# Sixteen early tiles in four places, and the one-hot matrices of block 1 made by three engines

## The edit

Early tiles use all four tile places (`EARLY_RING = 4`): the first two are loaded as before, the others after the last dot product, and tiles 0 to 3 for the second pass are loaded into the places as early tiles 12 to 15 are used. Of the batches of block 1, VectorE now makes n % 2 == 0 in place 0, GpSimd n % 4 == 1 in place 1 (eight small operations a batch, between its gathers), and ScalarE n % 4 == 3 as before, with its work cut into shorter parts between evictions. VectorE adds three rows per four batches where it added two, so 25 instead of 17 rows before and among the batches.

```diff
--- before.py
+++ after.py
@@ -73,7 +73,7 @@
 U_ROWS, V_ROWS = GROUPS * TOPK, GROUPS * TOPK
 AHEAD = 40
 EARLY = 16
-EARLY_RING = 2
+EARLY_RING = 4
 DIAGS = 4
 ADDED = list(range(AHEAD, V_ROWS))
 SUMS = list(range(AHEAD))
@@ -291,10 +291,6 @@
 
         def pair(j):
             return PS[:, 2 * (j % 2):2 * (j % 2) + 2, :]
-
-        def by_dve(n):
-
-            return n - n // 4 + (0 if n % 4 == 3 else 1)
 
         def landing(p):
 
@@ -428,7 +424,8 @@
         picks_turned = signal("picks_turned", NB)
         picks_taken = signal("picks_taken", NB)
         hot0_ready = signal("hot0_ready", NHOT)
-        hot1_ready = signal("hot1_ready", NHOT - NHOT // 4)
+        hot1_ready = signal("hot1_ready", NHOT // 2)
+        hot_pool_ready = signal("hot_pool_ready", NHOT // 4)
         hot_act_ready = signal("hot_act_ready", NHOT // 4)
         built = signal("built", 2 * NHOT)
         evicted = signal("evicted", 2 * NHOT)
@@ -552,12 +549,10 @@
                     stop_until(sp, "sp", query_done.sem, query_done.upto(l, before[-1] + 1 if before else 3 if name in ("hi0", "lo0") else 4))
                     load_query(j)
                 stop_until(sp, "sp", query_done.sem, query_done.upto(l, QPIECES))
-                for i in range(EARLY_RING):
+                for i in range(2):
                     load_early(i)
                 stop_until(sp, "sp", dotted.sem, dotted.upto(l, 2))
-                for i in range(EARLY_RING, TILES):
-                    load_tile(i)
-                for i in range(EARLY_RING, EARLY):
+                for i in range(2, EARLY):
                     load_early(i)
                 for i in range(EARLY_RING):
                     load_tile(i)
@@ -958,11 +953,13 @@
                         pe.wait_ge(hot0_ready.sem, hot0_ready.upto(l, n + 1))
                     elif n % 4 == 3:
                         pe.wait_ge(hot_act_ready.sem, hot_act_ready.upto(l, n // 4 + 1))
+                    elif n % 4 == 1:
+                        pe.wait_ge(hot_pool_ready.sem, hot_pool_ready.upto(l, n // 4 + 1))
                     else:
-                        pe.wait_ge(hot1_ready.sem, hot1_ready.upto(l, by_dve(n)))
+                        pe.wait_ge(hot1_ready.sem, hot1_ready.upto(l, n // 2 + 1))
                     if m >= 2:
                         pe.wait_ge(evicted.sem, evicted.upto(l, m - 1))
-                    w = hot[:, n % 2] if b == 0 else hot_act if n % 4 == 3 else hot[:, (by_dve(n) - 1) % 2]
+                    w = hot_act if b == 1 and n % 4 == 3 else hot[:, n % 2]
                     for u in range(BATCH):
                         mm = pe.matmul(PS[:, 6 + n % 2, u * NKEYS:(u + 1) * NKEYS], w[:, 0, u, :], w[:, 1, u, :],
                                        start=True, stop=True)
@@ -1367,19 +1364,20 @@
                         a = act.activation(hot[:, n % 2, 1, u, :], hot[:, n % 2, 1, u, :], ACT.Copy, scale=turned_picks[:, 0, t:t + 1])
                     a.then_inc(hot0_ready.sem, 1)
 
-                def hot_distance(n):
-
-                    for w, source in ((0, 2), (1, 1)):
-                        for u in range(BATCH):
-                            t = BATCH * n + u
-                            act.activation(hot_act[:, w, u, :], const("iota"), ACT.Abs, bias=turned_picks[:, source, t:t + 1], scale=-1.0)
+                def hot_distance(n, parts):
+
+                    for w, u in parts:
+                        t = BATCH * n + u
+                        act.activation(hot_act[:, w, u, :], const("iota"), ACT.Abs, bias=turned_picks[:, 2 - w, t:t + 1], scale=-1.0)
                     act.drain()
 
+                def hot_match(n, w):
+
+                    act.activation(hot_act[:, w], hot_act[:, w], ACT.Relu, bias=1.0, scale=-1.0)
+                    act.drain()
+
                 def hot_values(n):
 
-                    both = hot_act.rearrange("p w u n -> p (w u n)")
-                    act.activation(both, both, ACT.Relu, bias=1.0, scale=-1.0)
-                    act.drain()
                     for u in range(BATCH):
                         t = BATCH * n + u
                         a = act.activation(hot_act[:, 1, u, :], hot_act[:, 1, u, :], ACT.Copy, scale=turned_picks[:, 0, t:t + 1])
@@ -1430,13 +1428,20 @@
                 gelu(1)
                 take_picks(1)
                 act.drain()
-                hot_distance(3)
+                pairs = [(w, u) for w in range(2) for u in range(BATCH)]
+                hot_distance(3, pairs)
+                hot_match(3, 0)
+                hot_match(3, 1)
                 hot_values(3)
                 for n in range(NHOT):
                     evict(1, n)
                     if n % 4 == 3 and n + 4 < NHOT:
-                        hot_distance(n + 4)
+                        hot_distance(n + 4, pairs[:5])
+                    if n % 4 == 0 and n > 3:
+                        hot_distance(n + 3, pairs[5:])
+                        hot_match(n + 3, 0)
                     if n % 4 == 1 and n > 4:
+                        hot_match(n + 2, 1)
                         hot_values(n + 2)
                 act.activation(rms[:], ones[:, 0:NB], ACT.Sqrt)
                 if l + 1 < DEPTH:
@@ -1505,6 +1510,16 @@
                                             in_offset=bass.IndirectOffsetOnAxis(ap=idx[:, b, k:k + 1], axis=0)
                                             ).then_inc(v_loaded[r % VRING].sem, 16)
 
+                def make_hot(n):
+
+                    pool.wait_ge(built.sem, built.upto(l, NHOT + (n - 3 if n > 1 else 0)))
+                    for u in range(BATCH):
+                        t = BATCH * n + u
+                        pool.tensor_scalar(hot[:, 1, 0, u, :], const("iota"), turned_picks[:, 2, t:t + 1], None, ALU.is_equal)
+                        p = pool.tensor_scalar(hot[:, 1, 1, u, :], const("iota"), turned_picks[:, 1, t:t + 1], turned_picks[:, 0, t:t + 1],
+                                               ALU.is_equal, ALU.mult)
+                    p.then_inc(hot_pool_ready.sem, 1)
+
                 def rows_issued(r):
 
                     if r % TOPK == (14 if r < TOPK else 13) and r // TOPK < GROUPS - 1:
@@ -1524,6 +1539,12 @@
                         ahead += 1
                 for r in range(ahead, V_ROWS):
                     fetch_v(r)
+                    if r == AHEAD + VRING - 1:
+                        pool.wait_ge(picks_taken.sem, picks_taken.upto(l, 2))
+                        make_hot(1)
+                    m = r - AHEAD - VRING
+                    if m > 0 and m % 3 == 1 and m // 3 + 1 < NHOT // 4:
+                        make_hot(4 * (m // 3 + 1) + 1)
 
 
         @block.vector
@@ -2189,9 +2210,8 @@
 
                 def make_hot(n):
 
-                    place = (by_dve(n) - 1) % 2
-                    before = [m for m in range(n) if m % 4 < 3]
-                    dve.wait_ge(built.sem, built.upto(l, NHOT + (before[-2] + 1 if len(before) > 1 else 0)))
+                    place = 0
+                    dve.wait_ge(built.sem, built.upto(l, NHOT + (n - 1 if n > 0 else 0)))
                     ts = slice(BATCH * n, BATCH * (n + 1))
                     dve.tensor_tensor(hot[:, place, 0], bc(const("iota").unsqueeze(1), [P, BATCH, NKEYS]),
                                       bc(turned_picks[:, 2, ts].unsqueeze(2), [P, BATCH, NKEYS]), ALU.is_equal)
@@ -2244,14 +2264,14 @@
                 add_row(ADDED[0])
                 dve.wait_ge(picks_taken.sem, picks_taken.upto(l, 2))
                 for n in range(NHOT):
+                    if n % 2 == 0:
+                        make_hot(n)
                     if n % 4 < 3:
-                        make_hot(n)
-                    if n % 2 == 1:
-                        add_row(ADDED[1 + n // 2])
+                        add_row(ADDED[1 + 3 * (n // 4) + n % 4])
                 dve.wait_ge(v_summed.sem, v_summed.upto(l, SUMMED))
                 dve.tensor_tensor(xs[:, 0, DENSE:D], xs[:, 0, DENSE:D], bank(4, 2), ALU.add)
                 dve.drain()
-                for r in range(ADDED[17], V_ROWS):
+                for r in range(ADDED[25], V_ROWS):
                     add_row(r)
                 if l + 1 < DEPTH:
                     split_piece(l + 1, 0)
```

## The program it belongs to

```
pre = jnp.einsum('td,thkd->thk', xb, expert_u[ib])
act = jax.nn.gelu(pre.astype(jnp.float32), approximate=False) * gb
return jnp.einsum('thk,thkd->td', act.astype(xb.dtype), expert_v[ib])
```

## Baseline

| | |
|---|---|
| median of 3 runs | 3369.89 us (3367.35 to 3373.53) |
| profiled execution, its own time | 3370.55 us, span 3368.8 us |
| busy: TensorE, VectorE, ScalarE, GpSimd | 74%, 78%, 28%, 36% of the span |
| chain of work that ended last | PE 48%, DVE 30%, DMA 12% |
| line 984 (dense products) in that chain | 24% |
| DMA rate, 1210 to 1240 us (batches of layer 0) | 270 GB/s |
| DMA rate, 1270 to 1302 us (block 1 alone, early tiles again) | 410 GB/s |
| DMA rate, 1350 to 1400 us (both blocks) | 409 GB/s, TensorE busy 50.00 of 50.00 us |
| last row add of layer 0 starts; TensorE's dense products end | 1663.0 us; 1673.0 us |

### Profiler output for the unedited kernel

The page is one execution under the profiler, slowest core; times in us unless marked ns, Lnnn a source line. Parts: engine busy times, 40 slices in busy tenths (PEclk is TensorE's granted clock), DMA queues, the critical chain, the costliest instruction groups (busy, mean ns, idle before and its releaser), DMA issues.

```text
span 3368.8 us, 30670 instructions
## 1 busy us (share of the span) xinstructions
PE 2492.0 (74%) x10079; PEld 1672.6 (50%) x10079; DVE 2620.1 (78%) x3499; ACT 931.4 (28%) x1812; POOL 1225.0 (36%) x1058
## 2 busy tenths in 40 slices
PE   7999987612555088999989999977025540899998
PEld 7888876501332053444489787865013310534443
DVE  5776599998988995666467865999988899856665
ACT  5455400004871060000044544000058700600000
POOL 0000043334444435777400000433344443357774
PEclk9999998855776589999999999988567765999999
DMA  5445699999999989999944455999999999899997
GB/s 190 166 150 176 212 365 407 406 373 360 419 419 418 398 286 410 410 405 409 354 140 174 138 199 184 398 410 408 370 365 419 419 419 395 291 410 407 404 409 302
DMA packets 281984, 1127.89 MB, mean 335 GB/s; under 512 B 28953, under 2 KB 41441, under 8 KB 215265
## 3 DMA queue, kind: packets, MB, share of 16 engines
q0 software_dynamic: 147456, 805.37, 59.4%
q1 hardware_dynamic: 134368, 320.56, 26.1%
HBM read 1123.74 MB, written 2.10 MB: 334 GB/s over the span
## 4 chain that ended last, share of the span: by engine, by line
PE 48%; DVE 30%; DMA 12%; DVEq 4%; issue 4%; ACT 1%; POOL 1%; ACTq 0%; SPq 0%; POOLq 0%
PE PS L984 24%; DVE work L2140 22%; PE PS L605 18%; DMA work<-in_peer_u_dram,idx 8%; DMA late<-in_peer_v_dram 3%; DVEq L2023 2%; PE PS L967 1%; DVE gain L2024 1%; DVEq L2098 1%; DVE gain L2025 1%; DVE gain L2084 1%; DVE gain L2027 1%; DVE work L2097 1%; DVE gain L2029 1%; PE PS L661 1%
## 5 line engine op out<-in xcount | busy, mean ns | idle before, releaser
L2140 DVE CUSTOM_DVE_ANT_0 work<-work,PS 128x2048 f32<-128x2048 f32 x496 | 1111.0, 2284 | 66.8 <-DMA work<-in_peer_u_dram,idx 52.2
L1484 POOL DMA_INDIRECT work<-in_peer_u_dram,idx x512 | 501.3, 979 | 1644.0 <-DVEq L2104 879.9
L1504 POOL DMA_INDIRECT late<-in_peer_v_dram,idx x344 | 459.4, 1336 | 257.8 <-DVEq L2210 154.8
L2209 DVE SCALAR_TENSOR_TENSOR xs<-late,pre,xs 128x1024 f32<-128x1024 f32 x288 | 369.6, 1283 | 210.3 <-DMA late<-in_peer_v_dram,idx 209.3
L951 PE MATMUL PS<-cst,pre 128*128 128x128 f32 x4 | 1.9, 477 | 419.3 <-DVEq L2188 419.3
L977 PE MATMUL PS<-late,work 128*128 128x512 f32 x224 | 180.1, 951 | 173.5 <-DMA late<-in_peer_v_dram,idx 172.5
L1504 POOL DMA_INDIRECT hn<-in_peer_v_dram,idx x168 | 225.8, 1344 | 139.7 <-DVEq L2210 92.5
L605 PE MATMUL PS<-hi,hT_hi 128*128 128x512 f32 (+1 forms) x704 | 274.4, 390 | 2.1 <-DVE lo L1608 2.1
L984 PE MATMUL PS<-late 128*128 128x512 f32 x576 | 272.0, 595 | 3.3 <-DMA late<-in_peer_v_dram 3.3
L605 PE MATMUL PS<-lo,hT_hi 128*128 128x512 f32 (+1 forms) x704 | 268.3, 381 | 0.0
L605 PE MATMUL PS<-hi,hT_lo 128*128 128x512 f32 (+1 forms) x704 | 268.3, 381 | 0.0
(11 more groups left out here) (336 smaller groups left out, 4580.8 us busy)
## 6 DMA issues: line engine op xcount, KB each, us to landing
late<-in_peer_v_dram SPq DMA_DIRECT2D x160, 512.0 KB, 6.8
hn<-in_peer_v_dram SPq DMA_DIRECT2D x128, 512.0 KB, 6.8
raw<-in_w_in_dram SPq DMA_DIRECT2D x40, 1024.0 KB, 4.8
gain<-in_w_in_dram SPq DMA_DIRECT2D x38, 1024.0 KB, 4.8
raw<-in_w_out_dram SPq DMA_DIRECT2D x16, 1024.0 KB, 5.2
gain<-in_w_out_dram SPq DMA_DIRECT2D x16, 1024.0 KB, 5.2
work<-in_peer_query_dram SPq DMA_DIRECT2D x16, 512.0 KB, 7.0
query_raw<-in_peer_query_dram SPq DMA_DIRECT2D x8, 1024.0 KB, 11.0
```

The costliest lines, as they stand in the source:

```text
L1484: pool.indirect_dma_start(out=urow[r % URING], out_offset=None, in_=experts, in_offset=bass.IndirectOffsetOnAxis(ap=idx[:, b, k:k + 1], ax ...
L1504: pool.indirect_dma_start(out=vrow[r % VRING], out_offset=None, in_=halves_v, in_offset=bass.IndirectOffsetOnAxis(ap=idx[:, b, k:k + 1], a ...
L2140: dve.tensor_tensor_reduce(u, u, h, 1.0, 0.0, ALU.mult, ALU.add, pre[:, b, r % PICKS:r % PICKS + 1]).then_inc(u_free.sem, 1)
L2209: dve.scalar_tensor_tensor(out=x, in0=vrow[r % VRING], scalar=pre[:, b, k:k + 1], in1=x, op0=ALU.mult, op1=ALU.add)
```

## Forecast, written ahead of the run

The prediction took TensorE to set the end after the last dot product, with VectorE pacing block 1's batches. Savings of 2 and 4 us made about 6 us per layer, 12 in all: 3359 us, range 3346 to 3378.

## Measured

New time over old: 1.0173, so slower.

The changed kernel takes 3430.94 us (median of 4 runs, 3429.69 to 3431.93) against 3369.2 us for the kernel before (the three runs above and one more): ratio 1.0173, 95% interval 1.0161 to 1.0185. It is about 62 us slower.

What follows compares the result with a forecast made beforehand.

Steps and rivals of the forecast that it cites:

- VectorE needs 7.55 us instead of 7.8 us for a round, and saves 2 us a layer: Batches of block 1: two hot batches and three row adds take VectorE 7.55 us, not 7.8; eight rounds save 2 us per layer.
- The four places give 4 us a layer: First 16 tiles for block 1 alone: tiles requested four uses ahead spare TensorE waits for DMA, estimated 4 us per layer.
- GpSimd's compares take 0.35 to 0.5 us, so its round is 7 to 8 us, just beside VectorE's: Batches of block 1: 128-column compares scaled from 1.27 us for 512 columns; eight plus three gathers make GpSimd's round 7 to 8 us.
- The strongest way to slower: Batches: GpSimd's compares over 0.8 us, pacer at about 11 us a round, some 25 us lost per layer; slower overall 0.23.
- The late gathers: Within the strongest way to slower: with GpSimd as pacer, row gathers come late, as does the hot batch; no separate size.
- Nothing behind the batches gives it back: Stretch where both blocks run: TensorE is always busy, so the lead gained earlier is kept to the end.

## Looking back

### Why the prediction was wrong

The main cause, outright: GpSimd needs 11.9 us for what it has to do in a round of four batches (eight compares at 0.97 us on average, three row gathers at 1.11 us, and gaps), where VectorE had needed 7.8 us for its share. TensorE waits for the last compare (22.8 us of waits in layer 0), and the batch stage, in which the weight matrix of the second token block is built, grows from 65 to 95 us in each of two layers. That part of the change alone, put on the kernel before, gave 3441.6 us against 3372.6 us on the same chip (ratio 1.0209); with three quarters of GpSimd's compares taken out of the changed kernel it took 3378.5 us (ratio 1.0017 to the kernel before), against 3430.9 us for the whole change (ratio 1.0173). The forecast was 3359 us with a range up to 3378; measured were 3430.9 us.

**VectorE needs 7.55 us instead of 7.8 us for a round, and saves 2 us a layer: without effect, and too large in any case.** VectorE's instructions hardly changed in length (its 512-column compare takes 0.72 us where it took 0.69), but VectorE was no longer the pacer: it waits 31.0 us of layer 0's batches for TensorE. Its single place and third row add are not what slowed the kernel: with a quarter of GpSimd's compares the round was 8.55 us, and that was ScalarE's. The forecast also left ScalarE out of the sum. With the kernel before given four places alone, TensorE waited up to 0.37 us for ScalarE in six of the eight rounds of layer 0, 7.64 us apart, while VectorE's own were 7.78 us apart. So a faster VectorE could have shortened a round from 7.78 to 7.64 us at best, about 1 us a layer (an estimate from these rows).

**The four places give 4 us a layer: right.** With them alone the kernel went from 3372.6 to 3363.9 us on one chip, 8.7 us for two layers. The first tiles for block 1 alone are there when the batches end, and the waits of 1.47 and 1.91 us for them are gone. The next wait, 2.29 us at the fifth tile in that run, is for the DMA again.

**GpSimd's compares take 0.35 to 0.5 us, so its round is 7 to 8 us, just beside VectorE's: the step that failed.** The price was drawn from 1.27 us for a tensor-tensor operation of 512 columns, scaled down by its columns. Three gathers with their gaps were reckoned at 4.2 us and took 4.1; the compares were reckoned at 2.8 to 4 us for eight and took 7.8. Two errors are in that term. First, the price of a larger operation of another kind does not scale down to it: undisturbed, the compare with one operation took 0.59 us and that with two took 0.79 us at 128 columns, 5.5 us for eight. Second, that sample came from another stretch and says nothing of VectorE running long operations beside it. In the batches VectorE's work holds GpSimd up: each compare that ran 0.9 us or more beside a row add took 1.2 to 1.9 us, and with the row adds cut to 8 of 1024 columns (one run) the average compare fell from 0.97 to 0.77 us and the batch stage from 94.8 to 79.0 us. So of the 29.5 us lost in layer 0 about 16 hang on the row adds. Of the other 14 about 8 are the plain cost of compares and gathers at their shortest (an estimate), and the rest goes with what still lengthened them in that run.

The Trainium skill, SBUF — State Buffer, section "Who interferes with whom", has GpSimd share one port pair with VectorE, and says that a VectorE instruction with two inputs in SBUF contends with a GpSimd instruction that reads SBUF. The trace agrees: the row add reads two tensors, and a compare that starts with it takes 1.64 us where 0.59 is its shortest. The Trainium skill, GPSIMD Engine Reference, section "Key points", puts elementwise work on VectorE at about twice the speed of GpSimd. For the small compare with two operations the ratio measured is larger, 0.79 against 0.28 us, and the measurement decides.

**The strongest way to slower was named, and its chance was too low.** All ways to slower together had 0.23. It said compares over 0.8 us, a pacer of about 11 us a round, some 25 us lost a layer, 3410 us. What came is that mechanism with 0.97 us, 11.9 us, 30 us a layer and 3431 us. The late gathers, which it named as well, did no harm of their own: the stretch behind the batches kept its length. By the forecast's own numbers GpSimd already stood at 7 to 8 us against a limit of 7.55 us: with no room left, an error of 0.1 us in one compare costs eight of them a round and 64 a layer, 6 us.

**ScalarE's finer parts were not priced at all.** Its matrix for every fourth batch is made in shorter pieces with evictions between them. Put on together with the four places they left the kernel at 3374.7 against 3372.4 us, where the four places alone gained 8.7. They make that matrix 1.28 us late in seven of eight rounds, a round of 8.55 us and a batch stage of 69.5 us instead of 63.1, because an eviction in the middle waits 0.56 us for TensorE and the match in two halves takes 0.2 us longer. In the changed kernel this is hidden, since GpSimd is slower still; it would have been the next limit, and with a quarter of GpSimd's compares left this limit held the kernel at 3378.5 us.

**Nothing behind the batches gives it back: right.** TensorE is busy without a break in the stretch for both blocks, and from the end of layer 0's batches to the next layer it is 417 to 421 us in the profiles of all eight kernels. So a microsecond lost in the batches is a microsecond of the kernel.

### What to carry to other kernels

An engine that is busy 36% of the span can have no room in the stage where it is given more. Add up its work for one round of that stage, the old and the new, and ask for a clear margin below the present pacer, not a tie. Price a small operation on GpSimd from one of that size and kind, and under the load that will run beside it: here scaling down a larger one gave 0.35 to 0.5 us where the shortest was 0.59 and 0.79, and VectorE's two-input operations beside it made that 0.97 on average. Ask also which engine is next behind the pacer, since it caps what a relief of the pacer can give. When a change has three parts, price each; here one gained 9 us, one gave that back, and one lost 69 us alone and hid both.

### What the runs showed that was not expected

The same 128-column compare on GpSimd took from 0.59 to 1.65 us, and with a second operation from 0.79 to 1.89 us, with what VectorE did at the same time. GpSimd's gather instructions had such long ones too: in layer 0's batches of the changed kernel up to 1.69 us, against 0.94 us at best. The delay can fall on the other side. Here a compare begins just ahead of a row add and keeps its 0.79 us, and the row add takes 1.50 us where 1.28 is usual (the lines of two timelines):

```profile
1211.08 0.79 POOL L1519 TENSOR_SCALAR cst<-cst,qp_odd 128x128 f32<-128x128 f32 x1
...
1211.09 1.50 DVE L2229 SCALAR_TENSOR_TENSOR xs<-hn,pre,xs 128x1024 f32<-128x1024 f32 x1
```

Behind a wait TensorE is also slower for a while. In the batches of the changed kernel its granted clock averaged 0.68, 0.94, 0.80 and 0.92 in four windows from 1182 to 1302 us, where the kernel before had 0.79, 1.00, 0.94 and 0.89, and a tile's four products took 3.25 us after a wait of 4.90 us for GpSimd, where 1.88 us is usual:

```profile
1195.21 2.08 PE L964 MATMUL PS<-cst 128*128 128x128 f32 x8 [4.90 <-POOL cst L1519]
...
1197.08 3.25 PE L981 MATMUL PS<-late 128*128 128x512 f32 x4
...
1201.95 1.88 PE L981 MATMUL PS<-late 128*128 128x512 f32 x4
```

The eight one-hot products ahead of it took 2.08 us where 1.05 to 1.16 us is usual, about the ratio of the two clock levels, 1.2 and 2.4 GHz. GpSimd sets the pace here and never waits for TensorE in layer 0's batches, so these slow products are in the shadow of its next compares and no separate loss.
